# ScalarE multiplies the attention probabilities of groups two to four by their reciprocal sums, and the top-k search gets a tile of its own for the signed scores

## The chip, the cores and the metric

The kernel runs on the eight cores of one Trainium2 chip. Each core owns 128 rows of the second block's output (and 256 rows of the first block, since the second block's attention looks back one chunk); the cores share nothing but the memory they read. The metric is the device time of one execution in microseconds, taken from the slowest core, as the median of several runs.

## The reference, cut to what matters

Two transformer layers follow each other. The change lies in the attention of the first one, which picks 256 keys for each query by an index score and then runs a softmax over them:

```
s = einsum('bqhd,bkd->bqhk', qi, ki);  score = einsum('bqhk,bqh->bqk', relu(s), wi)
score = where(causal, score, -inf);  _, sel = top_k(score, 256)
logits = einsum('bqhd,bqkd->bqhk', q, c_sel) * ATTN_SCALE
p = softmax(where(valid, logits, -inf), axis=-1)
out = einsum('bqhk,bqkd->bqhd', p, c_sel)
```

There are 8 heads, 1040 tokens with the 16 meta tokens, and latents of width 128 that serve as keys and as values. Around it stand a projection of the input, a pooling branch, a convolution branch, three gates, an output projection and a gated MLP; the second layer follows with a windowed attention, a memory attention and its own gating.

## The kernel before

All five engines run a list of instructions written out in the code, with semaphores between them; nothing is scheduled automatically. Weights come in panels of 128x1024 numbers: SyncE loads a panel into `raw`, ScalarE casts it to `ring_hi` (L1018), GpSimd or VectorE subtracts to make `ring_lo` (L2051, L1408), and TensorE multiplies both halves with both halves of the activations, three matmuls for each product (`three`, L595).

**The search.** Instead of sorting, a threshold for the 256th score is built bit by bit, 31 rounds long, for two blocks of 128 queries at once. Block 0 (912 keys) is counted on VectorE (L1657), block 1 (1040 keys) on ScalarE with `Sign` (L1210). Before the search, the scores are multiplied in place by `turn_by`, which is 1 or -1 for each query (L1647). After it, `choose(b, step)` turns the scores of block b into an additive mask in eight steps; its step 1 multiplies the scores by `turn_by` again (L1699), which restores them. Block 0 is chosen before the attention, block 1 inside its first loop.

**The attention** has four groups, g = 0 to 3: query block 0 with heads 0 to 3 and 4 to 7, then block 1 with the same. `NCH[g]` chunks of 128 keys (8, 8, 9, 9; the last has 16 keys) are walked by r. Loop g does two things. It turns the probabilities of group g chunk by chunk with TensorE (`turn`, L786), splits them into `pt_hi` (ScalarE, `prob_high`, L1233) and `pt_lo` (VectorE, `prob_low`, L1765), and multiplies them with the latents (`weigh`, three matmuls of 512 columns). And it prepares the four heads of group g+1: `logits` on TensorE, `mask` on VectorE (adds the mask, takes the row maximum, L1743 to L1752), `exp` on ScalarE (with the row sum, L1225), and `probabilities` on VectorE (reciprocal of the row sum L1758, multiplication of the row L1760). In pass r the queues hold, one after the other:

```
TensorE : [filler], turn(g, r+2), logits(head r), weigh(g, r)
ScalarE : [filler's cast and gate], prob_high(g, r+2), exp(head r-1)
VectorE : [filler], prob_low(g, r+2), mask(head r), probabilities(head r-2), [choose(1, r) in loop 0]
```

`turn(g, r+2)` and `weigh(g, r)` wait for `pt_lo` of chunk r; `turn(g, 0)` waits for all four heads of group g; at the end of a loop ScalarE and VectorE read the result (`o_hi` L1256, `o_lo` L1792), which for loop 0 also waits for the mask of block 1. Fillers are dense products (gates and branch projections) put between the attention's matmuls: seven in loop 0, one each in loops 1, 2 and 3.

Of the kernel before, what the change touches and what calls it, by code (L numbers as in the profile page):

```python
# [218 lines left out]
def build(nc, I, out, rb_scratch):  # L219
    with ExitStack() as ctx:  # L220
# [83 lines left out]
        unseen = place("unseen", [P, sum(KEYS)], F32, XH + 8 * D)  # L304
        tested_2 = place("tested_2", [P, KEYS[1]], F32, KI)
# [131 lines left out]
        logit_full, mask_part, masked, nm_done, exp_done, inv_done, prob_done = (sem(n) for n in ("logit_full", "mask_part", "masked", "nm_done", "exp_done", "inv_done", "prob_done"))  # L437
# [50 lines left out]
        CH0 = [sum(NCH[:g]) for g in range(5)]  # L488

# [27 lines left out]
        with nc.Block() as block:  # L517
# [50 lines left out]
            def _(pe):  # L568
# [206 lines left out]
                def turn(g, r):  # L775
                    b, n = g // 2, CH0[g] + r
                    k = chunk_keys(b, r)
                    if r == 0:
                        pe.wait_ge(prob_done, 4 * g + 4)
                    if n == 0:  # L780
                        pe.wait_ge(tail_read, 1)
                        has_left(LAST_IN[1])
                    if n >= 2:
                        pe.wait_ge(ptlo_done, n - 1)
                    for h in range(4):
                        mm = pe.transpose(ps[0:k, n % 2, P * h:P * h + P], logit[:, g % 2, h, P * r:P * r + k], ident[:, :])  # L786
                    mm.then_inc(trans_full, 1)
# [216 lines left out]
            def _(act):  # L1004
# [201 lines left out]
                for i in range(TOP_BIT + 1):  # L1206

                    act.wait_ge(cand_done, i + 1)
                    act.wait_ge(signed, 2)
                    act.activation(part(tested, 1), part(score, 1), ACT.Sign, bias=of(cand, 1), accum_out=of(count, 1)).then_inc(lead_done, 1)  # L1210
                    prepare(min(PANEL_AT["cb", 0] + 1 + PACE * i // 10, PANEL_AT["wa", 3] + 2))
                    for key in beside(2 * i) + beside(2 * i + 1):
                        dense(key)
# [7 lines left out]
                def exp(n):  # L1221
                    g, h = divmod(n, 4)
                    nk = KEYS[g // 2]
                    act.wait_ge(nm_done, n + 1)
                    act.activation(logit[:, g % 2, h, 0:nk], logit[:, g % 2, h, 0:nk], ACT.Exp, bias=neg_max[:, g % 2, h:h + 1],  # L1225
                                   scale=ATTN_SCALE, accum_out=row_sum[:, g % 2, h:h + 1]).then_inc(exp_done, 1)

# [174 lines left out]
            def _(dve):  # L1402
# [243 lines left out]
                for b in range(2):  # L1646
                    dve.tensor_scalar(part(score, b), part(score, b), of(turn_by, b), None, ALU.mult).then_inc(signed, 1)  # L1647
# [5 lines left out]
                for i in range(TOP_BIT + 1):  # L1653
# [3 lines left out]
                    dve.tensor_scalar(part(tested, 0), part(score, 0), of(cand, 0), of(rank, 0), ALU.is_lt, ALU.add, accum_out=of(count, 0)).then_inc(count_done, 1)  # L1657
# [19 lines left out]
                def choose(b, step, tested, equal, prior):  # L1677
# [4 lines left out]
                    if step == 0 and b:  # L1682
# [6 lines left out]
                        dve.tensor_scalar(tested, x, of(below_cand, 1), of(rank, 1), ALU.is_le, ALU.add, accum_out=of(count, 1)).then_inc(done, 1)  # L1689
# [5 lines left out]
                    if step == 1:  # L1695
# [3 lines left out]
                        dve.tensor_scalar(x, x, of(turn_by, b), None, ALU.mult).then_inc(done, 1)  # L1699
                    if step == 2:  # L1700
                        dve.wait_ge(done, at + 2)
                        dve.tensor_scalar(tested, x, t, 0.0, ALU.is_gt, ALU.add, accum_out=of(seen, b)).then_inc(done, 1)
                    if step == 3:
# [5 lines left out]
                        dve.wait_ge(done, at + 3)  # L1709
                        dve.tensor_scalar(of(need, b), of(seen, b), -1.0, float(TOP_K), ALU.mult, ALU.add).then_inc(done, 1)  # L1710
                    if step == 4:

                        dve.wait_ge(done, at + 4)
                        dve.tensor_tensor_scan(prior, equal, equal, 0.0, ALU.add, ALU.max).then_inc(done, 1)
                    if step == 5:
                        dve.wait_ge(done, at + 6)
                        dve.scalar_tensor_tensor(out=equal, in0=prior, scalar=of(need, b), in1=equal, op0=ALU.is_le, op1=ALU.mult).then_inc(done, 1)
                    if step == 6:
                        dve.wait_ge(done, at + 7)
                        dve.scalar_tensor_tensor(out=x, in0=x, scalar=t, in1=equal, op0=ALU.is_gt, op1=ALU.add).then_inc(done, 1)  # L1720
                    if step == 7:
                        dve.wait_ge(done, at + 8)
# [31 lines left out]
                def probabilities(n):  # L1754
# [3 lines left out]
                    dve.reciprocal(inv_sum[:, g % 2, h:h + 1], row_sum[:, g % 2, h:h + 1]).then_inc(inv_done, 1)  # L1758
                    dve.wait_ge(inv_done, n + 1)
# [413 lines left out]
```

## Time and profile before

| | us |
|---|---|
| median of 3 runs | 670.82 (664.51 to 672.82) |
| profiled execution | 672.23 |
| its span on the slowest core (core 1) | 670.0 |
| spans of the eight cores | 655.7 to 670.0 |
| TensorE busy on core 1 | 626.8 |
| VectorE busy | 453.1 |
| ScalarE busy | 387.3 |
| GpSimd busy | 417.5 |

The span goes from the first to the last instruction; the 2.23 us between it and the profiled time lie around the span. A busy share is a mean over stages with different limits, and matmuls overlap, so a busy TensorE isn't one at its peak; what a stage is bound by is read from the waits inside that stage. In a row of the timeline, the bracket at the end says how long the engine had been idle before it and which instruction released it. A PEclk of 1.00 is the full granted TensorE clock.

### The profile page before, as it was taken

How to read it: one execution, taken by the hardware profiler on the slowest of the kernel's cores; microseconds unless marked ns; L12 is line 12 of the kernel's file. 1: busy time of each engine (PE TensorE's matmuls, PEld its weight loads, DVE VectorE, ACT ScalarE, POOL GpSimd, SP SyncE). 2: the span in 40 equal slices, each digit the busy share in tenths (PEclk: the TensorE clock that was granted, in tenths of full speed). 3: DMA queues.
4: the chain of work that ended last, by engine and by line, in shares of the span. 5: the costliest groups of instructions: out<-in, count | busy, mean ns of one | idle time of the engine just before them, and what ended most of it. 6: DMA issues, size and time to landing. Idle time of an engine off the chain costs nothing.

```text
span 670.0 us, 12156 instructions; the slowest of 8 cores (655.7 to 670.0 us)
## 1 busy us (share of the span) xinstructions
PE 626.8 (94%) x4632; PEld 591.4 (88%) x4632; DVE 453.1 (68%) x830; ACT 387.3 (58%) x644; POOL 417.5 (62%) x521
## 2 busy tenths in 40 slices
PE   2989999999999899998999999999999999988895
PEld 1889999999999899876899999999999999976683
DVE  3862898889878789877368765765766344436874
ACT  4763776577885546555466563543543654466762
POOL 1345899879994796510494664754655555755684
PEclk9989888888887899998999999999999999999979
DMA  8633344535555353204154458757955566646630
GB/s 262 228 95 95 95 120 133 157 111 177 161 153 170 112 156 96 65 0 126 52 170 161 156 189 261 218 173 167 340 180 142 154 206 189 198 151 222 210 108 32
DMA packets 29009, 103.69 MB, mean 155 GB/s; under 512 B 3332, under 2 KB 3976, under 8 KB 28824
## 3 DMA queue, kind: packets, MB, share of 16 engines
q1 hardware_dynamic: 28056, 99.72, 48.4%
q10 hardware_dynamic: 896, 3.21, 1.5%
q8 instruction: 37, 0.61, 0.4%
q14 instruction: 20, 0.16, 0.1%
HBM read 102.38 MB, written 0.53 MB: 154 GB/s over the span
## 4 chain that ended last, share of the span: by engine, by line
PE 71%; DVE 9%; POOL 6%; DMA 5%; ACT 5%; issue 2%; SPq 1%; POOLq 0%; DVEq 0%; ACTq 0%
PE ps L595 65%; POOL ring_lo L2051 4%; DMA raw<-in_panels 3%; PE ps L657 2%; PE ps L786 2%; ACT ring_hi L1018 2%; DMA raw_more<-in_panels 1%; POOL more_lo L2051 1%; PE ps L715 1%; DVE pt_lo L1765 1%; DMA x_rows<-in_x_rot 1%; DVE logit L1760 1%; DVE logit L1743 1%; DVE x_rows L1459 1%; DVE relu_s L1440 1%
## 5 line engine op out<-in xcount | busy, mean ns | idle before, releaser
L2051 POOL TENSOR_TENSOR ring_lo<-raw,ring_hi 128x256 fp32r<-128x256 f32 (+1 forms) x376 | 310.8, 860 | 166.8 <-ACT ring_hi L1018 166.6
L1018 ACT CAST ring_hi<-raw 128x1024 fp32r<-128x1024 f32 (+1 forms) x127 | 131.0, 1039 | 38.9 <-PE ps L595 30.8
L595 PE MATMUL ps<-xo_hi,ring_hi 128*128 128x256 f32 (+1 forms) x344 | 105.5, 307 | 1.3 <-ACT gate L1188 1.3
L595 PE MATMUL ps<-xo_lo,ring_hi 128*128 128x256 f32 (+1 forms) x344 | 103.9, 302 | 0.0
L595 PE MATMUL ps<-xo_hi,ring_lo 128*128 128x256 f32 (+1 forms) x344 | 103.7, 301 | 0.0
L595 PE MATMUL ps<-hn_hi,ring_hi 128*128 128x256 f32 x352 | 100.4, 285 | 1.2 <-POOL ring_lo L2051 0.9
L595 PE MATMUL ps<-hn_lo,ring_hi 128*128 128x256 f32 x352 | 99.6, 283 | 0.0
L595 PE MATMUL ps<-hn_hi,ring_lo 128*128 128x256 f32 x352 | 99.6, 283 | 0.0
L2051 POOL TENSOR_TENSOR ring_lo<-raw_more,ring_hi 128x256 fp32r<-128x256 f32 (+1 forms) x72 | 57.4, 828 | 43.4 <-ACT ring_hi L1018 43.4
L595 PEld LDWEIGHTS ps<-xo_hi,ring_hi 128*128 128x128 f32 x344 | 73.5, 214 | 4.7 <-issue 4.1
L595 PEld LDWEIGHTS ps<-xo_lo,ring_hi 128*128 128x128 f32 x344 | 73.6, 214 | 0.2
L595 PEld LDWEIGHTS ps<-xo_hi,ring_lo 128*128 128x128 f32 x344 | 73.7, 214 | 0.0
L595 PEld LDWEIGHTS ps<-hn_hi,ring_hi 128*128 128x128 f32 x352 | 67.5, 192 | 2.6 <-POOL ring_lo L2051 1.3
L595 PEld LDWEIGHTS ps<-hn_lo,ring_hi 128*128 128x128 f32 x352 | 67.5, 192 | 0.2 <-issue 0.2
L595 PEld LDWEIGHTS ps<-hn_hi,ring_lo 128*128 128x128 f32 x352 | 67.5, 192 | 0.0
L1408 DVE TENSOR_TENSOR ring_lo<-raw,ring_hi 128x1024 fp32r<-128x1024 f32 (+1 forms) x33 | 43.1, 1307 | 10.0 <-ACT ring_hi L1018 9.8
L595 PE MATMUL ps<-a_hi,ring_hi 128*128 128x256 f32 x176 | 49.8, 283 | 0.0
L595 PE MATMUL ps<-a_lo,ring_hi 128*128 128x256 f32 x176 | 49.8, 283 | 0.0
L595 PE MATMUL ps<-a_hi,ring_lo 128*128 128x256 f32 x176 | 49.8, 283 | 0.0
L1018 ACT CAST ring_hi<-raw_more 128x1024 fp32r<-128x1024 f32 (+1 forms) x33 | 33.3, 1021 | 20.3 <-PE ps L595 14.4
L1210 ACT ACTIVATE tested<-score,cand 128x1040 f32<-128x1040 f32 x31 | 36.1, 1164 | 11.2 <-DVE cand L1670 11.0
L1534 DVE SCALAR_TENSOR_TENSOR score<-relu_s,w_tok,score 128x456 f32<-128x456 f32 (+2 forms) x40 | 35.4, 884 | 6.6 <-ACT relu_s L1139 3.3
(431 smaller groups left out, 1708.1 us busy)
## 6 DMA issues: line engine op xcount, KB each, us to landing
raw<-in_panels SPq DMA_DIRECT2D x137, 512.0 KB, 3.7
raw_more<-in_panels SPq DMA_DIRECT2D x33, 512.0 KB, 4.7
x_rows<-in_x_rot ACTq DMA_DIRECT2D x4, 512.0 KB, 13.8
x_rows<-in_x_rot SPq DMA_DIRECT2D x4, 512.0 KB, 14.1
rows<-in_rows SPq DMA_DIRECT2D x1, 1538.0 KB, 10.0
raw_more<-in_panels SPq DMA_DIRECT2D x4, 384.0 KB, 4.1
raw<-in_panels SPq DMA_DIRECT2D x4, 384.0 KB, 3.7
mem_rows<-in_mem SPq DMA_DIRECT2D x2, 512.0 KB, 4.2
```

Source lines behind the costliest of these rows:

```text
L595: mm = pe.matmul(out_, a[x], b[y], start=first and i == 0, stop=last and i == 2)
L657: mm = pe.transpose(ps[:, 4 + c % 4, o:o + k], row[:, P * c:P * c + P], ident[0:k, 0:k])
L715: mm = pe.matmul(ps[:, 4 + r, 0:w], a[32 * r:32 * r + 32, hg, P * blk:P * blk + P], kk[32 * r:32 * r + 32, k0:k0 + w], start=i == 0, stop= ...
L786: mm = pe.transpose(ps[0:k, n % 2, P * h:P * h + P], logit[:, g % 2, h, P * r:P * r + k], ident[:, :])
L1018: act.copy(w_parts(p)[0], raw_of(p)).then_inc(whi_done, 1)
L1210: act.activation(part(tested, 1), part(score, 1), ACT.Sign, bias=of(cand, 1), accum_out=of(count, 1)).then_inc(lead_done, 1)
L1408: dve.tensor_tensor(lo, raw_of(p), hi, ALU.subtract).then_inc(wlo_dve, 1)
L1440: dve.tensor_tensor_reduce(squares_junk, x_rows[:, r, :], x_rows[:, r, :], 1.0, 0.0, ALU.mult, ALU.add, ss[:, r:r + 1]).then_inc(row_sq_dv ...
L1459: dve.tensor_scalar(own_rows[:, r - 7, :] if r >= 7 else x_rows[0:n, r, :], x_rows[0:n, r, :], rstd[0:n, r:r + 1], None, ALU.mult).then_in ...
L1534: dve.scalar_tensor_tensor(out=score[:, a:a + w], in0=relu_s[:, r, 0:w], scalar=w_tok[:, blk, h:h + 1], in1=score[:, a:a + w], op0=ALU.mul ...
L1743: o = dve.tensor_tensor_reduce(logit[:, g % 2, h, 0:main], flat(logits_bank(n), main), score[:, SC_AT[b]:SC_AT[b] + main], 1.0, SENT, ALU. ...
L2051: o = pool.tensor_tensor(lo[:, wide * j:wide * j + wide], src[:, wide * j:wide * j + wide], hi[:, wide * j:wide * j + wide], ALU.subtract)
```

## The change

Three things change. For the heads of groups one to three by number (the second to fourth group), VectorE computes only the reciprocal, and a new function `normalised` on ScalarE multiplies the row, in place, in the pass in which VectorE did it; `turn` waits for a new semaphore `prob_act` for these groups. In VectorE's pass, `probabilities` now stands ahead of `mask`. And the multiplication by `turn_by` ahead of the search writes to a new tile `signed_s`, from which the search reads, so that both multiplications back (step 1 of `choose`, one for each block) are dropped.

```diff
+        signed_s = place("signed_s", [P, sum(KEYS)], F32, XROWS + 24 * D)
...
+        def by_act(n):
+
+            return n >= 4
...
                     if r == 0:
-                        pe.wait_ge(prob_done, 4 * g + 4)
+                        pe.wait_ge(prob_done, 4)
+                        if g:
+                            pe.wait_ge(prob_act, 4 * g)
...
-                    act.activation(part(tested, 1), part(score, 1), ACT.Sign, bias=of(cand, 1), accum_out=of(count, 1)).then_inc(lead_done, 1)
+                    act.activation(part(tested, 1), part(signed_s, 1), ACT.Sign, bias=of(cand, 1), accum_out=of(count, 1)).then_inc(lead_done, 1)
...
+                def normalised(n):
+                    g, h = divmod(n, 4)
+                    nk = KEYS[g // 2]
+                    act.wait_ge(inv_done, n + 1)
+                    act.activation(logit[:, g % 2, h, 0:nk], logit[:, g % 2, h, 0:nk], ACT.Copy, scale=inv_sum[:, g % 2, h:h + 1]).then_inc(prob_act, 1)
...
                         if g < 3 and 1 <= r < 5:
                             exp(4 * (g + 1) + r - 1)
+                        if g < 3 and 2 <= r < 6:
+                            normalised(4 * (g + 1) + r - 2)
...
-                    dve.tensor_scalar(part(score, b), part(score, b), of(turn_by, b), None, ALU.mult).then_inc(signed, 1)
+                    dve.tensor_scalar(part(signed_s, b), part(score, b), of(turn_by, b), None, ALU.mult).then_inc(signed, 1)
...
-                        dve.tensor_scalar(x, x, of(turn_by, b), None, ALU.mult).then_inc(done, 1)
...
                     dve.reciprocal(inv_sum[:, g % 2, h:h + 1], row_sum[:, g % 2, h:h + 1]).then_inc(inv_done, 1)
+                    if by_act(n):
+                        return
...
+                        if g < 3 and 2 <= r < 6:
+                            probabilities(4 * (g + 1) + r - 2)
                         if g < 3 and r < 4:
                             mask(4 * (g + 1) + r)
-                        if g < 3 and 2 <= r < 6:
-                            probabilities(4 * (g + 1) + r - 2)
```

The order of TensorE and of GpSimd stays the same. On ScalarE, from the exponential of the last head of group 3 to the end of loop 2 (`pt_hi` is a cast of a turned chunk, `logit` the row of a head, `o_hi` the loop's result), there stood before:

```order
L1225 ACTIVATE logit,row_sum<-logit,neg_max 128x1040
L1233 CAST pt_hi<-ps 128x512
L1233 CAST pt_hi<-ps 16x512
L1256 CAST o_hi<-ps 128x4x128
L1233 CAST pt_hi<-ps 128x512 x5
```

and now:

```order
L1233 ACTIVATE logit,row_sum<-logit,neg_max 128x1040
L1240 ACTIVATE logit<-logit,inv_sum 128x1040
L1247 CAST pt_hi<-ps 128x512
L1240 ACTIVATE logit<-logit,inv_sum 128x1040
L1247 CAST pt_hi<-ps 16x512
L1272 CAST o_hi<-ps 128x4x128
L1247 CAST pt_hi<-ps 128x512 x5
```

The multiplications of the last two heads now stand ahead of the casts of the last two chunks. On VectorE, pass 3 and the first part of pass 4 of loop 2 (`pt_lo` is the low half of a turned chunk, the ISA rows are the masking of a head and of its last 16 keys with their row maxima) were before:

```order
L1765 TENSOR_TENSOR pt_lo<-ps,pt_hi 128x512
L1743 ISA logit,row_max<-ps,score 128x1024
L1743 ISA row_max 128x1
L1748 ISA logit,row_max<-tail_s,score,row_max 128x16
L1748 ISA row_max 128x1
L1752 TENSOR_SCALAR neg_max<-row_max 128x1
L1758 RECIPROCAL inv_sum<-row_sum 128x1
L1760 TENSOR_SCALAR logit<-logit,inv_sum 128x1040
L1765 TENSOR_TENSOR pt_lo<-ps,pt_hi 128x512
```

and are now:

```order
L1782 TENSOR_TENSOR pt_lo<-ps,pt_hi 128x512
L1773 RECIPROCAL inv_sum<-row_sum 128x1
L1758 ISA logit,row_max<-ps,score 128x1024
L1758 ISA row_max 128x1
L1763 ISA logit,row_max<-tail_s,score,row_max 128x16
L1763 ISA row_max 128x1
L1767 TENSOR_SCALAR neg_max<-row_max 128x1
L1782 TENSOR_TENSOR pt_lo<-ps,pt_hi 128x512
```

The multiplication of the row is gone from it, and the reciprocal has moved ahead of the masking, so that it follows the chunk's `pt_lo` at once.

## Rows read from the trace of the kernel before

**Rows 1.** Spans and mean granted TensorE clocks of cores

```profile
core 1: 670.0 us, clock 0.940
...
core 3: 655.7 us, clock 0.985
```

**Rows 2.** Stretches, core 1: length; busy PE, PEld, DVE, ACT, POOL; PEclk, DMA, GB/s

```profile
274.00:292.00 18.00, 16.25 (x89) 12.62 (x88) 15.36 (x38) 11.22 (x20) 3.91 (x6) 1.00 0.10 31
292.00:310.00 18.00, 16.87 (x100) 13.89 (x99) 14.49 (x37) 11.21 (x19) 2.82 (x4) 1.00 0.02 1
```

**Rows 3.** TensorE's timeline, core 1: loop 1, loop 2, start of loop 3

```profile
275.13 0.66 PE L786 MATMUL ps<-ident,logit 128*128 128x128 f32 x4 [0.29 <-DVE pt_lo L1765]
...
290.15 0.49 PE L595 MATMUL ps<-pt_hi,ck_hi 16*128 16x512 f32 x1 [0.49 <-DVE pt_lo L1765]
...
299.88 0.60 PE L786 MATMUL ps<-ident,logit 128*128 128x128 f32 x4
...
302.41 0.60 PE L786 MATMUL ps<-ident,logit 128*128 128x128 f32 x4
...
311.25 0.49 PE L595 MATMUL ps<-pt_hi,ck_hi 16*128 16x512 f32 x1 [0.49 <-DVE pt_lo L1765]
...
314.20 1.11 PE L786 MATMUL ps<-ident,logit 128*128 128x128 f32 x4 [0.98 <-DVE pt_lo L1765]
```

**Rows 4.** VectorE's timeline, core 1, passes 3 and 4 of loop 2

```profile
303.66 0.15 DVE L1758 RECIPROCAL inv_sum<-row_sum 128x1 f32<-128x1 f32 x1
303.85 0.76 DVE L1760 TENSOR_SCALAR logit<-logit,inv_sum 128x1040 f32<-128x1040 f32 x1
304.52 0.68 DVE L1765 TENSOR_TENSOR pt_lo<-ps,pt_hi 128x512 fp32r<-128x512 f32 x1
...
307.59 0.68 DVE L1765 TENSOR_TENSOR pt_lo<-ps,pt_hi 128x512 fp32r<-128x512 f32 x1
```

**Rows 5.** VectorE's timeline, core 1, end of loop 0

```profile
266.51 0.68 DVE L1765 TENSOR_TENSOR pt_lo<-ps,pt_hi 16x512 fp32r<-16x512 f32 x1 [0.23 <-ACT pt_hi L1233]
...
267.30 0.71 DVE L1760 TENSOR_SCALAR logit<-logit,inv_sum 128x912 f32<-128x912 f32 x1
...
273.79 0.69 DVE L1792 TENSOR_TENSOR o_lo<-ps,o_hi 128x512 fp32r<-128x512 f32 x1 [0.71 <-ACT o_hi L1256]
```

**Rows 6.** ScalarE's timeline, core 1, loops 1 and 2

```profile
281.62 1.17 ACT L1225 ACTIVATE logit<-logit,neg_max 128x1040 f32<-128x1040 f32 x1 [0.15 <-DVE neg_max L1752]
...
301.25 1.17 ACT L1225 ACTIVATE logit<-logit,neg_max 128x1040 f32<-128x1040 f32 x1 [0.15 <-DVE neg_max L1752]
...
306.85 1.16 ACT L1225 ACTIVATE logit<-logit,neg_max 128x1040 f32<-128x1040 f32 x1 [0.69 <-DVE neg_max L1752]
...
308.01 0.57 ACT L1233 CAST pt_hi<-ps 128x512 fp32r<-128x512 f32 x1
...
312.83 1.07 ACT L1233 CAST pt_hi<-ps 128x512 fp32r<-128x512 f32 x2
```

**Rows 7.** ScalarE by line: count, ns least/median/most, first and last start

```profile
L1149 ACT CAST c_hi<-c_sq x1: 1091/1091/1091, 72.8 to 72.8; 128x1040 fp32r<-128x1040 f32 x1
L1261 ACT ACTIVATE m_hi<-mix x8: 413/418/420, 335.2 to 356.7; 128x256 fp32r<-128x256 f32 x8
L1290 ACT ACTIVATE hn_hi<-xt,vec x8: 508/509/510, 359.3 to 380.7; 128x256 fp32r<-128x256 f32 x8
```

**Rows 8.** VectorE's timeline, core 1, choosing block 0 after the search

```profile
212.95 0.69 DVE L1699 TENSOR_SCALAR score<-score,turn_by 128x912 f32<-128x912 f32 x1
```

**Rows 9.** Who TensorE waits for, core 3, 195 to 335: total, times, longest

```profile
PE ps L595 <- DVE row_max L1743: 1.2, 1, 1.2
```

**Rows 10.** Turning matmuls by line, core 0, then core 1

```profile
L786 PE MATMUL ps<-ident,logit x136: 270/272/331, 236.6 to 324.4; 128*128 128x128 f32 x120, 128*16 128x128 f32 x16
L786 PE MATMUL ps<-ident,logit x136: 270/272/472, 236.4 to 325.6; 128*128 128x128 f32 x120, 128*16 128x128 f32 x16
```

**Rows 11.** Chain of waits after the attention, core 1

```profile
325.91 25.46 PE ps L595 x201
```

More of the change, by code:

```diff
@@ L304, in build @@
         unseen = place("unseen", [P, sum(KEYS)], F32, XH + 8 * D)
+        signed_s = place("signed_s", [P, sum(KEYS)], F32, XROWS + 24 * D)
+        assert 24 * D + 4 * sum(KEYS) <= 33 * D
         tested_2 = place("tested_2", [P, KEYS[1]], F32, KI)
@@ L436, in build @@
         msq_done, mem_step, mrt_done, mem_scaled = (sem(n) for n in ("msq_done", "mem_step", "mrt_done", "mem_scaled"))
-        logit_full, mask_part, masked, nm_done, exp_done, inv_done, prob_done = (sem(n) for n in ("logit_full", "mask_part", "masked", "nm_done", "exp_done", "inv_done", "prob_done"))
+        logit_full, mask_part, masked, nm_done, exp_done, inv_done, prob_done, prob_act = (sem(n) for n in ("logit_full", "mask_part", "masked", "nm_done", "exp_done", "inv_done", "prob_done", "prob_act"))
         trans_full, pthi_done, ptlo_done, pv_step, ohi_done, olo_done = (sem(n) for n in ("trans_full", "pthi_done", "ptlo_done", "pv_step", "ohi_done", "olo_done"))
@@ L1656, in _ @@
                     dve.wait_ge(cand_done, i + 1)
-                    dve.tensor_scalar(part(tested, 0), part(score, 0), of(cand, 0), of(rank, 0), ALU.is_lt, ALU.add, accum_out=of(count, 0)).then_inc(count_done, 1)
+                    dve.tensor_scalar(part(tested, 0), part(signed_s, 0), of(cand, 0), of(rank, 0), ALU.is_lt, ALU.add, accum_out=of(count, 0)).then_inc(count_done, 1)
                     after = 1 << (bit - 1) if bit else 0
@@ L1688, in choose @@
                         dve.wait_ge(done, 2)
-                        dve.tensor_scalar(tested, x, of(below_cand, 1), of(rank, 1), ALU.is_le, ALU.add, accum_out=of(count, 1)).then_inc(done, 1)
+                        dve.tensor_scalar(tested, part(signed_s, 1), of(below_cand, 1), of(rank, 1), ALU.is_le, ALU.add, accum_out=of(count, 1)).then_inc(done, 1)
                         dve.wait_ge(done, 3)
@@ L1698, in choose @@
                         dve.tensor_tensor(t, of(cand, b), of(sign, b), ALU.mult).then_inc(done, 1)
-                        dve.tensor_scalar(x, x, of(turn_by, b), None, ALU.mult).then_inc(done, 1)
                     if step == 2:
-                        dve.wait_ge(done, at + 2)
+                        dve.wait_ge(done, at + 1)
                         dve.tensor_scalar(tested, x, t, 0.0, ALU.is_gt, ALU.add, accum_out=of(seen, b)).then_inc(done, 1)
@@ L1708, in choose @@
                         dve.tensor_scalar(equal, x, t, None, ALU.is_equal).then_inc(done, 1)
-                        dve.wait_ge(done, at + 3)
+                        dve.wait_ge(done, at + 2)
                         dve.tensor_scalar(of(need, b), of(seen, b), -1.0, float(TOP_K), ALU.mult, ALU.add).then_inc(done, 1)
                     if step == 4:
-                        dve.wait_ge(done, at + 4)
+                        dve.wait_ge(done, at + 3)
                         dve.tensor_tensor_scan(prior, equal, equal, 0.0, ALU.add, ALU.max).then_inc(done, 1)
                     if step == 5:
-                        dve.wait_ge(done, at + 6)
+                        dve.wait_ge(done, at + 5)
                         dve.scalar_tensor_tensor(out=equal, in0=prior, scalar=of(need, b), in1=equal, op0=ALU.is_le, op1=ALU.mult).then_inc(done, 1)
                     if step == 6:
-                        dve.wait_ge(done, at + 7)
+                        dve.wait_ge(done, at + 6)
                         dve.scalar_tensor_tensor(out=x, in0=x, scalar=t, in1=equal, op0=ALU.is_gt, op1=ALU.add).then_inc(done, 1)
                     if step == 7:
-                        dve.wait_ge(done, at + 8)
+                        dve.wait_ge(done, at + 7)
                         dve.wait_ge(mask_load, 16)
```

## The prediction

> **What bounds the kernel now.** I read the spans of the cores first: core 1 ends last, after 670.0 us, at a mean granted clock of 0.940, where core 3 has 0.985 and takes 655.7 [rows 1]. What the change gives or costs has to be read on core 1. Then the stretches of the attention on that core: in loop 1 (274 to 292) TensorE is idle for 18.00 - 16.25 = 1.75 us, and in loop 2 (292 to 310) for 18.00 - 16.87 = 1.13 us [rows 2]. That is small, and it caps what a lighter VectorE can return. TensorE's timeline says where it lies and behind what: 0.29 us at the start of loop 1, 0.49 us ahead of the last chunk of loops 1 and 2 (in loop 2 that lies behind 310), 0.98 us in loop 3, each time released by `pt_lo` on VectorE [rows 3]. Together 1.75 + 1.13 + 0.49 + 0.98 = 4.3 us.
>
> Why is `pt_lo` late? In pass 3 of loop 2 VectorE starts a `pt_lo` at 304.52 and the next at 307.59 [rows 4]: 3.07 us a pass, in which it also masks one head and finishes another (reciprocal 0.19 us and multiplication 0.67 us from start to next start). TensorE turns a chunk at 299.88 and the next at 302.41, so it needs 2.53 us for such a pass [rows 3]. So in loops 1 and 2 VectorE is the slowest of the three engines, and the change takes 0.67 us a pass away from it. The question is what ScalarE, which gets that work, has left.
>
> **The change, part by part.**
>
> *The dropped multiplications by `turn_by`.* The one for block 0 is 0.69 us on VectorE between the search and the first masking [rows 8]. On core 3 TensorE waits 1.2 us behind that masking [rows 9], and such a core gains up to 0.69 us. On core 1 TensorE doesn't wait for the masking there at all: its dense products and the gates between them last until the masks are done. I take 0 on the core that ends last. The one for block 1 lies inside loop 0, where VectorE catches up at every chunk, since each `pt_lo` waits for ScalarE's cast (the last one after 0.23 us idle [rows 5]): 0 as well. The search itself reads another tile of the same shape: 0.
>
> *The end of loop 0.* After the last `pt_lo` at 266.51 VectorE multiplies the last head (0.71 us), ends the choosing of block 1, and only then can `o_hi` and `o_lo` run, at 273.79 [rows 5]. TensorE waits 0.29 us for the chunk behind them [rows 3]. Without the multiplication this ends about 0.6 us earlier, and the whole wait goes, with about 0.1 us of restart: **-0.4 us**. Bounds: 0 and -0.6.
>
> *The multiplication on ScalarE.* Nothing in this trace multiplies a row of 1040 by a column on ScalarE, so I bound it. From below: the plain cast of 1040 takes 1.09 us [rows 7]. From above: the exponential of the same row, with a column as bias and a sum read out, starts at 306.85 and the next instruction starts at 308.01, 1.16 us a slot [rows 6]. What a column costs shows at 256: with one 0.508, without 0.413 us [rows 7], so 1.09 + 0.095 = 1.19 us for one alone. Two casts of a chunk in a row take 1.07 us where one alone takes 0.57, so a cast has a slot of 0.50 and neighbours overlap by 0.07 us or a little more [rows 6]. That makes **1.10 us a slot**; bounds 0.99 and 1.16.
>
> The Trainium skill gives this price too ("ScalarE: Activation LUTs", "What ACT_TABLE_LOAD costs"): 280 ns plus 0.833 ns for each element with one column operand, neighbours overlapping by 93 ns. An estimate from that is 1.05 us a slot, which would make the sum below 0.4 us smaller. The same page ("Rules for kernel authors") says to multiply on VectorE and not on ScalarE, which speaks against this change; the rows agree, 0.76 us there against 1.1 to 1.2 here.
>
> *ScalarE's pass.* In passes 2, 3 and 4 of loops 1 and 2 ScalarE now does an exponential (1.16), a multiplication (1.10) and a cast `pt_hi` (0.50): 2.76 us. TensorE takes 2.53, and VectorE falls to 3.07 - 0.67 = 2.40. **So the bound doesn't go to TensorE, it goes to ScalarE.** What stands behind each multiplication on ScalarE is the cast of the next chunk, for which `pt_lo`, `turn` and `weigh` wait, and in pass 5 the last multiplication itself waits for a reciprocal that VectorE does only after the `pt_lo` of that pass.
>
> Loop 1, step by step. The exponential of the second head started at 281.62 [rows 6]; with the 0.4 us from loop 0 it starts at 281.22. ScalarE then runs without a pause: 3 x 2.76 = 8.28, to 289.50, and the cast of chunk 7 is done 0.1 later. `pt_lo` takes 0.68 [rows 4], so `weigh` of chunk 7 can start at 290.35, against 290.15 before [rows 3]. And the reciprocal of the last head follows that `pt_lo` (0.60 to its slot's end, 0.15 for itself, 0.08 for hand-overs), so ScalarE multiplies that head from 290.4 to 291.6. `weigh` of chunk 7 took 0.9 us to 291.04, where `turn(2, 0)` began; now `turn(2, 0)` begins at 291.65: **+0.6 us** at the start of loop 2, the 0.4 us included.
>
> Loop 2. The exponential that started at 301.25 [rows 6] starts at 301.85, and three passes end at 310.13. Cast done 310.23, then the slot of `pt_lo` and the reciprocal, 0.83 again: the last multiplication starts at 311.06. Loop 2 has one chunk more, and its cast stands behind that multiplication: 311.06 + 1.10 = 312.16, cast 0.57, `pt_lo` 0.68, hand-overs 0.08, so `weigh` of chunk 8 starts at 313.5 where it started at 311.25 [rows 3]: **+2.2 us** in all. Loop 3 has no heads to prepare and keeps its length.
>
> *After the attention* TensorE runs 25 us without a wait [rows 11], and DMA was nearly idle in loop 2 (0.02 [rows 2]) because its buffers were full, so loads move with the consumers. I let the whole 2.2 us through.
>
> **Sum.** 672.23 for the profiled execution, of which 670.0 is span, plus 2.2 gives 674.4. That execution lies 1.4 us above the median of the runs, so against the median: 670.82 + 2.2 = **673.0 us**. Eight multiplications stand on this chain, so the bounds of their price are 8 x -0.11 = -0.9 and 8 x +0.06 = +0.5; with those of loop 0 that is +1.1 to +3.1, or 671.9 to 673.9.
>
> **The rivals.**
>
> *The clock falls once more (slower).* On core 1 the turning matmul at 314.20 takes 1.11 us, behind 0.98 us of idle time, and the same four matmuls take 0.60 at 299.88 and 302.41 [rows 3]: for some 3 us the clock is at the lower of its two levels, 1.2 instead of 2.4 GHz. Core 0 has the same waits and no such fall (longest turning matmul 331 ns against 472), and its attention lasts 324.4 - 236.6 = 87.8 us against 89.2 [rows 10]. So a fall costs 1.4 us, and the same idle time brings it on one core and not on the other. The change makes the idle time longer: at the end of loop 1 by the 0.4 us that its start gains and the 0.6 us that its end loses, about 2.5 instead of 1.75 - 0.29 = 1.46, and at the end of loop 2 by 1.6 more. If core 1 falls twice: 673.0 + 1.4 = 674.4. It decides from the point where the waits at the end of loop 1 also bring a fall. The Trainium skill ("TensorE: Matmul & The Clock Gate", "Part 1: The HAM clock gate") says the clock is set by how busy the engine was just before; the trace agrees as far as the fall follows on waits.
>
> *ScalarE keeps up (faster).* If the multiplication costs ScalarE less than 0.87 us a slot, its pass is under TensorE's 2.53, and the waits of loops 1 and 2 shrink instead of growing. With the 0.4 us of loop 0 alone this is 670.4; if all 4.3 us of waits went, 666.5, and with the fall of the clock gone too, 665.1. Against it: every row of 1040 on ScalarE costs 1.09 us or more.
>
> *The loss is taken up later.* If a DMA or GpSimd sets the pace of the MLP behind the attention, its panels come at their own time and the 2.2 us vanish: 670.8. For it speaks that DMA was idle in loop 2; against it that it was idle because nothing was freed, and that TensorE runs 25 us without a wait.
>
> **How the numbers follow.** Forecast as summed 0.45, a further fall of the clock 0.27, ScalarE keeps up 0.18, taken up later 0.10. The predicted time is that of the first, 673.0. The cases with their bounds cover 670.4 to 675.3, but for the far end of the faster one; the runs of the kernel before spread from 664.51 to 672.82 around 670.82, so the median of a few runs can lie 2 us or so to either side, and the faster case reaches to 666.5: range 667.0 to 676.5. A difference of 2%, 13.4 us, is about what a measurement of this kernel can tell from no change; no case comes near it. Faster by over 2%: 0.02, within 2%: 0.95, slower by over 2%: 0.03.
>
> **What would show it.** In the changed kernel's profile: the multiplication at about 1.15 us; ScalarE without idle time between the exponential of the second head and the cast of chunk 7 in loops 1 and 2; TensorE's waits there longer, with `pt_lo` behind ScalarE's cast instead of VectorE's own queue; the 0.29 us at the start of loop 1 gone; loop 3 starting later against loop 0 by about 2 us; the time from first to last turning matmul at 87.8 + 2.2 = 90.0 us without a fall of the clock and 91.4 with one. I am wrong if the waits shrink, if that multiplication takes under 0.95 us, or if loops 1 and 2 get shorter.

## The result and the profile after

The changed kernel takes 670.21 us (median of 20 runs) and the kernel before, run beside it, 667.55 us. The ratio is **1.0061, with an interval of 1.0036 to 1.0087**: 4.1 us slower (2.4 to 5.8). The prediction was a median of 673.0, which is 2.2 us above the 670.82 known then. The direction, the engine and the place were right; the size, 2.2 us, is at the lower end of what was measured. Of the 18 runs behind the ratio, six have two cores at a mean granted clock of 0.93 to 0.94 and take 675.7 to 678.2 us, while the other twelve have a mean of 669.6, which is 2.3 us above the mean of 667.2 of the 17 runs of the kernel before under 670 us, so that the change costs 2.3 to 4.1 us.

One number misleads at first. The profiled execution of the changed kernel has a shorter span on its slowest core than that of the kernel before [rows 1].

```profile
core 0: 661.8 us, clock 0.978
core 1: 666.5 us, clock 0.978
...
core 3: 666.4 us, clock 0.975
```

The clock beside it says why: cores 0 and 1 of the kernel before were at a mean of 0.94, and these are at 0.98. A stretch of one profile says what that is, and where: on core 1 of the kernel before, ahead of the attention, the granted clock was 0.81 from 222 to 234 us, and core 0 shows the same. The other six cores ran the same program without it (means of 0.98 and above), so it is no mark of the kernel. So I compare the attention alone, from the first to the last turning matmul. For cores 0, 1 and 2 of the changed kernel that line reads (count, shortest, median and longest in ns, first and last start):

```profile
L794 PE MATMUL ps<-ident,logit x136: 270/272/475, 224.7 to 319.3; 128*128 128x128 f32 x120, 128*16 128x128 f32 x16
L794 PE MATMUL ps<-ident,logit x136: 270/272/477, 230.5 to 323.8; 128*128 128x128 f32 x120, 128*16 128x128 f32 x16
L794 PE MATMUL ps<-ident,logit x136: 270/272/477, 225.0 to 316.8; 128*128 128x128 f32 x120, 128*16 128x128 f32 x16
```

The attention lasts 94.6, 93.3 and 91.8 us there, where cores 0 and 1 had 87.8 and 89.2 before [rows 10]. Over all eight cores the mean went from 88.7 to 93.3, +4.6 us, and what lies behind the last turning matmul stayed (343.0 and 342.9 on the mean). The loss is inside the attention, and nothing behind it takes it up.

TensorE's timeline of the changed kernel on core 1, in which the bracket is the idle time and what ended it, answers to [rows 3]:

```profile
264.98 1.09 PE L794 MATMUL ps<-ident,logit 128*128 128x128 f32 x8
...
268.75 0.60 PE L794 MATMUL ps<-ident,logit 128*128 128x128 f32 x4
...
284.08 0.49 PE L601 MATMUL ps<-pt_hi,ck_hi 16*128 16x512 f32 x1 [1.69 <-DVE pt_lo L1782]
...
285.39 1.94 PE L794 MATMUL ps<-ident,logit 128*128 128x128 f32 x8 [0.35 <-issue]
...
305.90 0.50 PE L601 MATMUL ps<-pt_hi,ck_hi 128*128 128x512 f32 x1 [1.37 <-DVE pt_lo L1782]
...
308.35 0.50 PE L601 MATMUL ps<-pt_hi,ck_hi 16*128 16x512 f32 x1 [1.48 <-DVE pt_lo L1782]
...
309.43 1.97 PE L794 MATMUL ps<-ident,logit 128*128 128x128 f32 x8
...
311.95 1.12 PE L794 MATMUL ps<-ident,logit 128*128 128x128 f32 x4 [0.55 <-DVE pt_lo L1782]
```

The wait at the start of loop 1 (0.29) is gone. The last chunk of loop 1 now comes after a wait of 1.69 us, and the last two of loop 2 after 1.37 and 1.48. And the first eight turning matmuls of loops 2 and 3 take 1.94 and 1.97 us, where those of loop 1 take 1.09. `pt_lo` is named as the releaser; ScalarE's timeline for loop 1 shows who keeps `pt_lo` waiting (L1233 the exponential, L1240 the new multiplication, L1247 the cast):

```profile
275.18 1.17 ACT L1233 ACTIVATE logit<-logit,neg_max 128x1040 f32<-128x1040 f32 x1 [0.15 <-DVE neg_max L1767]
...
276.35 1.15 ACT L1240 ACTIVATE logit<-logit,inv_sum 128x1040 f32<-128x1040 f32 x1
277.40 0.56 ACT L1247 CAST pt_hi<-ps 128x512 fp32r<-128x512 f32 x1
277.87 1.17 ACT L1233 ACTIVATE logit<-logit,neg_max 128x1040 f32<-128x1040 f32 x1
...
280.08 0.57 ACT L1247 CAST pt_hi<-ps 128x512 fp32r<-128x512 f32 x1
...
282.76 0.56 ACT L1247 CAST pt_hi<-ps 16x512 fp32r<-16x512 f32 x1
284.13 1.16 ACT L1240 ACTIVATE logit<-logit,inv_sum 128x1040 f32<-128x1040 f32 x1 [0.81 <-DVE inv_sum L1773]
```

ScalarE has no idle time from 275.18 to the end of the last cast; its pass is 280.08 - 277.40 = 2.68 us. VectorE, which went from one `pt_lo` to the next without a pause in pass 3 before [rows 4], now waits for ScalarE's cast in each pass:

```profile
278.00 0.69 DVE L1782 TENSOR_TENSOR pt_lo<-ps,pt_hi 128x512 fp32r<-128x512 f32 x1 [0.33 <-ACT pt_hi L1247]
...
280.68 0.69 DVE L1782 TENSOR_TENSOR pt_lo<-ps,pt_hi 128x512 fp32r<-128x512 f32 x1 [0.32 <-ACT pt_hi L1247]
...
283.35 0.68 DVE L1782 TENSOR_TENSOR pt_lo<-ps,pt_hi 16x512 fp32r<-16x512 f32 x1 [1.91 <-ACT pt_hi L1247]
```

The rest is in TensorE's clock. In stretches of 6 us of core 1 (length; busy PE, PEld, DVE, ACT, POOL; PEclk, DMA share, GB/s):

```profile
282.00:288.00 6.00, 3.95 (x18) 3.12 (x17) 2.15 (x5) 4.17 (x7) 0.00 (x0) 0.75 0.00 0
...
306.00:312.00 6.00, 3.97 (x15) 2.48 (x15) 2.06 (x3) 3.31 (x5) 0.00 (x0) 0.75 0.81 316
312.00:318.00 6.00, 6.00 (x28) 5.21 (x29) 2.76 (x4) 2.50 (x5) 0.00 (x0) 0.69 0.01 3
```

The granted clock falls twice: at the start of loop 2 and, for longer, at the start of loop 3. Counting such stretches below 0.98 on all cores, the kernel before has a fall at the start of loop 2 on one core and at the start of loop 3 on four; the changed kernel has them on seven and on eight.

### The profile page after: what moved, and what is told of

The parts are those of the page before. It is cut to its first block, busy times and chain, and to the rows that moved or that the text cites. A ratio compares the mean times of both kernels' runs of the same rounds, so it can differ in the third digit from the quotient of the medians.

```text
span 666.5 us, 12154 instructions; the slowest of 8 cores (659.5 to 666.5 us)
## 1 busy us (share of the span) xinstructions
PE 614.0 (92%) x4632; PEld 577.4 (87%) x4632; DVE 440.0 (66%) x816; ACT 399.4 (60%) x656; POOL 416.9 (63%) x521
## 4 chain that ended last, share of the span: by engine, by line
PE 58%; ACT 6%; POOL 5%; DVE 5%; issue 4%; DMA 1%; POOLq 0%; DVEq 0%; SPq 0%; ACTq 0%
PE ps L601 55%; POOL ring_lo L2068 4%; PE ps L794 2%; DMA raw<-in_panels 1%; ACT logit L1233 1%; ACT ring_hi L1026 1%; ACT pt_hi L1247 1%; ACT tested L1218 1%; POOL more_lo L2068 1%; DVE logit L1758 1%; ACT p L1374 0%; POOL early_lo L2068 0%; DVE pt_lo L1782 0%; DVE cv L1604 0%; ACT logit L1240 0%
## 5 line engine op out<-in xcount | busy, mean ns | idle before, releaser
L601 PE MATMUL ps<-xo_hi,ring_hi 128*128 128x256 f32 (+1 forms) x344 | 100.2, 291 | 7.9 <-POOL ring_lo L2068 5.1
L601 PE MATMUL ps<-xo_lo,ring_hi 128*128 128x256 f32 (+1 forms) x344 | 98.0, 285 | 0.0
L601 PE MATMUL ps<-xo_hi,ring_lo 128*128 128x256 f32 (+1 forms) x344 | 97.9, 284 | 0.0
L601 PEld LDWEIGHTS ps<-xo_hi,ring_hi 128*128 128x128 f32 x344 | 65.9, 192 | 12.2 <-POOL ring_lo L2068 6.5
L601 PEld LDWEIGHTS ps<-xo_lo,ring_hi 128*128 128x128 f32 x344 | 65.9, 191 | 0.2
L601 PEld LDWEIGHTS ps<-xo_hi,ring_lo 128*128 128x128 f32 x344 | 65.9, 192 | 0.0
L1218 ACT ACTIVATE tested<-signed_s,cand 128x1040 f32<-128x1040 f32 x31 | 36.1, 1164 | 12.8 <-DVE cand L1686 12.2
L1782 DVE TENSOR_TENSOR pt_lo<-ps,pt_hi 128x512 fp32r<-128x512 f32 (+1 forms) x34 | 23.2, 688 | 25.5 <-ACT pt_hi L1247 25.5
```

What stands on the lines that cost most here:

```text
L601: mm = pe.matmul(out_, a[x], b[y], start=first and i == 0, stop=last and i == 2)
L1218: act.activation(part(tested, 1), part(signed_s, 1), ACT.Sign, bias=of(cand, 1), accum_out=of(count, 1)).then_inc(lead_done, 1)
L1782: dve.tensor_tensor(pt_lo[0:k, n % 3, :], ps[0:k, n % 2, :], pt_hi[0:k, n % 3, :], ALU.subtract).then_inc(ptlo_done, 1)
```

## The experiments

Two theories for the missing part, 2 us by the ratio, stood against each other. *ScalarE alone*: its pass costs the whole loss, about 4 us by the ratio, and the falls are a sign of it. *ScalarE and the clock*: the pass costs under 2 us, and the longer waits bring the clock down, which costs the rest. A third suspect was the tile for the signed scores. All kernels that were timed ran in turn with the kernel before on the same chip.

**The two halves of the change, apart.** `signed_only` is the kernel before with the new tile, `scale_only` the changed kernel without it:

```diff
  signed_only (against the kernel before)
+        signed_s = place("signed_s", [P, sum(KEYS)], F32, XROWS + 24 * D)
...
-                        dve.tensor_scalar(x, x, of(turn_by, b), None, ALU.mult).then_inc(done, 1)
...
  scale_only (against the changed kernel)
-        signed_s = place("signed_s", [P, sum(KEYS)], F32, XROWS + 24 * D)
...
+                        dve.tensor_scalar(x, x, of(turn_by, b), None, ALU.mult).then_inc(done, 1)
```

> The kernel before with the tile for the signed scores alone; every multiplication of the probabilities stays on VectorE. If ScalarE's longer pass in loops 1 and 2 (and the clock that falls behind it) is the whole loss, this costs nothing: 0 to -0.7 us against the kernel before, since block 1 is chosen 0.7 us earlier inside loop 0. The rival, that part of the loss comes from the search on the new tile or from the shifted choosing, expects +1 us or more.

> The changed kernel with the scores signed in place and turned back, as before the change; ScalarE still multiplies the heads of groups two to four. ScalarE's pass as the cause expects the whole loss, +4 to +4.5 us against the kernel before. The rival, that the signed tile has a share in the loss, expects 1 us or more less than the changed kernel's +4.

Measured: `signed_only` 667.42 us, ratio 0.9964 (0.9935 to 0.9994); `scale_only` 671.86 us, ratio 1.0065 (1.0027 to 1.0102). The whole loss is ScalarE's multiplication (with the order of VectorE that goes with it), and the tile costs nothing. Whether it gains is not settled: the first run says 0.4 to 4.3 us, while the second has the same ratio as the full change. In the profiles, the attention of `scale_only` takes 94.4 us on the mean, 1.1 more than with the tile, but with the same waits on core 1 (1.69, 1.37 and 1.48 us): there it is the falls of the clock that last longer, and what the tile has to do with that stays open. The 0.29 us at the start of loop 1 tells where the gain at the end of loop 0 comes from: it is still there with the tile alone (0.31 on core 1) and gone in `scale_only`. On core 3, the only one without a fall of the clock, `signed_only`'s attention takes the 87.8 us of the cores without a fall in the kernel before (on the mean of its eight cores it takes 89.6):

```profile
L788 PE MATMUL ps<-ident,logit x136: 270/272/329, 232.3 to 320.1; 128*128 128x128 f32 x120, 128*16 128x128 f32 x16
```

**The multiplication on ScalarE where there is room.** In `scale_g1` ScalarE multiplies the second group only, inside loop 0:

```diff
-            return n >= 4
+            return 4 <= n < 8
...
-                        if g < 3 and 2 <= r < 6:
+                        if g < 3 and 2 <= r < 6 and by_act(4 * (g + 1) + r - 2):
                             normalised(4 * (g + 1) + r - 2)
...
```

> The changed kernel with only the heads of the second group (inside loop 0) on ScalarE; those of the third and fourth group go back to VectorE, which multiplies them right behind the reciprocal. If what counts is that ScalarE has no time left in loops 1 and 2, whose TensorE passes are 2.53 us, then loop 0, which TensorE's seven fillers make longer, has room: -0.4 us (0 to -1.0) against the kernel before, no wait at the start of loop 1, loops 1 and 2 about as before. The rival, that each multiplication on ScalarE costs its excess over VectorE wherever it stands, expects a third of the loss: +1.4 us.

Measured: 667.29 us, ratio 0.9984 (0.9957 to 1.0011). The rival's +1.4 us lies outside. The wait at the start of loop 1 is gone, as expected. Loops 1 and 2 aren't quite as before: with the multiplication ahead of the masking, the waits on core 1 are 0.66 and 0.91 us in loop 1 and 0.66, 0.58 and 0.50 in loop 2, and the clock falls at the start of loop 2 on all eight cores; the attention takes 89.0 to 89.1 us on six and 92.1 to 92.2 on two that have both falls. At 1.4 us for the one fall, an estimate without it is 87.6. So four multiplications of 1.05 us on ScalarE (the row of 912) cost nothing that this run can show where TensorE has its own fillers to do.

**The waits filled with idle products.** `busy_wait` leaves the changed kernel's schedule as it is and gives TensorE matmuls whose result nobody reads, in the three waits:

```diff
+                SPARE = {(1, 7): 6, (2, 7): 5, (2, 8): 5}
+                def spare(g, count):
+                    n = 4 * (g + 2)
+                    pe.wait_ge(masked, n - 1)
+                    for i in range(count):
+                        pe.matmul(ps[:, logits_bank(n), 0:BANK], c_hi[:, 0:P], c_hi[:, 0:BANK], start=True, stop=True)
...
+                        if (g, r) in SPARE:
+                            spare(g, SPARE[g, r])
                         weigh(g, r)
```

> The changed kernel with 16 idle products of TensorE (their result is never read) in the waits at the end of loop 1 (6) and loop 2 (5 and 5); nothing else starts earlier. The clock theory: the granted clock no longer falls at the starts of loops 2 and 3, no turning matmul takes longer than 331 ns, the span from the first to the last turning matmul shrinks from 93.3 to about 90.5 us, and the time is 2.8 us below the changed kernel's, about +1.3 us against the kernel before. The rival, that ScalarE's pass alone makes the whole loss, expects the changed kernel's time, +4 us or a little more.

Measured: 665.66 us, ratio 0.9969 (0.9935 to 1.0002), against 1.0061 for the changed kernel. TensorE does 16 products more and the kernel is faster. On core 1 the end of loop 1 and the starts of loops 2 and 3 read (L813 are the idle products):

```profile
283.80 1.54 PE L813 MATMUL ps<-c_hi 128*128 128x512 f32 x6
285.65 0.50 PE L601 MATMUL ps<-pt_hi,ck_hi 16*128 16x512 f32 x1 [0.31 <-DVE pt_lo L1792]
...
286.97 1.07 PE L794 MATMUL ps<-ident,logit 128*128 128x128 f32 x8 [0.35 <-issue]
...
309.38 1.09 PE L794 MATMUL ps<-ident,logit 128*128 128x128 f32 x8
```

Eight turning matmuls take 1.07 and 1.09 us where they took 1.94 and 1.97, and the line of all turning matmuls, on core 1 and on core 2, the only one that still has a fall (at the start of loop 3), is:

```profile
L794 PE MATMUL ps<-ident,logit x136: 270/272/330, 232.1 to 321.5; 128*128 128x128 f32 x120, 128*16 128x128 f32 x16
L794 PE MATMUL ps<-ident,logit x136: 270/272/476, 228.9 to 319.8; 128*128 128x128 f32 x120, 128*16 128x128 f32 x16
```

That is 89.4 us on seven cores. It parts the two causes: **ScalarE's pass costs 89.4 - 87.8 = 1.6 us, and the two falls cost 93.3 - 89.4 = 3.9 us** on the mean of the cores. I had expected 90.5 us, since I had priced both falls at 1.4, and a time 1.3 us above the kernel before, which lies outside the interval (-4.3 to +0.1). The gain in time against the changed kernel is 0.92% of 668, 6.1 us by the two ratios, with some 2.8 us of uncertainty either way; the 3.9 of the attention is inside that, and so is the 3.4 between the mean of 669.6 above and the 666.2 of the 12 runs of `busy_wait`.

**One wait at a time.** Two kernels, of one execution each, keep the idle products in one place only:

```diff
  busy_loop1 (against busy_wait)
-                SPARE = {(1, 7): 6, (2, 7): 5, (2, 8): 5}
+                SPARE = {(1, 7): 6}
  busy_loop2 (against busy_wait)
-                SPARE = {(1, 7): 6, (2, 7): 5, (2, 8): 5}
+                SPARE = {(2, 7): 5, (2, 8): 5}
```

> The changed kernel with idle products in the wait at the end of loop 1 alone (6). The clock theory, told apart by place: no fall at the start of loop 2, the one at the start of loop 3 stays on most cores; the attention at 89.4 us plus what the later fall costs, about 91.8 us. If the two places aren't apart (a fall later is brought on by the earlier one), both go and it is 89.4.

> The changed kernel with idle products in the waits at the end of loop 2 alone (5 and 5). By place: the fall at the start of loop 2 stays on most cores and the later one goes; the attention at 89.4 + 1.4 = 90.8 us. The rival, one fall that brings on the other, expects both to stay, 93.2.

The places are apart. `busy_loop1` has no fall at the start of loop 2 and one at the start of loop 3 on all eight cores, and its attention takes 91.3 to 92.2 us; `busy_loop2` has it the other way round, with 90.8 to 91.0 on four cores and 92.1 on four. (The two single executions took 667.50 and 668.87 us.) On core 6 of the first and core 7 of the second:

```profile
L794 PE MATMUL ps<-ident,logit x136: 270/272/476, 223.9 to 315.2; 128*128 128x128 f32 x120, 128*16 128x128 f32 x16
```

```profile
L794 PE MATMUL ps<-ident,logit x136: 270/272/447, 229.5 to 320.3; 128*128 128x128 f32 x120, 128*16 128x128 f32 x16
```

Against the 89.4 us without a fall, the one behind loop 1 costs 1.4 us (2.7 on four cores) and the one behind loop 2, where two waits stand close together, 1.9 to 2.8.

**The same in the kernel before.** `busy_before` puts 2, 2 and 4 idle products into its waits; `fill3` (with the new tile) covers loop 3's wait with work that is there anyway:

```diff
  busy_before (against the kernel before)
+                SPARE = {(1, 7): 2, (2, 8): 2, (3, 0): 4}
...
+                        if (g, r) in SPARE:
+                            spare(g, SPARE[g, r])
  fill3 (against signed_only)
-FILL_AT = [(0, r) for r in range(7)] + [(1, 0), (2, 0), (3, 3)]
+FILL_AT = [(0, r) for r in range(7)] + [(1, 0), (2, 0), (3, 0)]
```

> The kernel before with 8 idle products of TensorE (their result is never read) in its waits: 2 at the end of loop 1, 2 at the end of loop 2, 4 in the wait of loop 3; nothing else is changed. The clock theory: the attention at 87.8 us on all eight cores, where five of eight had 89.2 to 89.4; 1.0 to 1.4 us below the kernel before. The rival, that the falls don't follow the waits, expects the same time and falls on most cores.

> The kernel before with the tile for the signed scores, and the filler of loop 3 moved from pass 3 to pass 0, where TensorE waits 0.98 us for the first chunk's low half. If the falls of the clock at the start of loop 3 come from that wait: no fall on any core, the attention at 87.8 - 1.0 = 86.8 us on all eight, the time 2 to 4 us below the kernel before. The rival, that the falls come from the shorter waits ahead of it or from elsewhere, expects falls on most cores still and about 1 us less than the signed tile alone.

`busy_before`: 667.39 us, ratio 0.9996 (0.9971 to 1.0021). The attention did what the clock theory expects, 87.7 to 88.0 us on seven cores; core 3 had a fall at the start of loop 2 and 89.5. But the interval of the time holds both the -1.0 to -1.4 us that I expected and no change at all. The mean over the cores fell by 0.7 us only (88.7 to 88.0), and that is the better measure: the slowest core is mostly one that came late to the attention (the first turning matmul starts between 224.5 and 235.3 us in this run), so the number of falls it has is chance. The mean span of all eight cores over the runs compared fell by 1.4 us (660.96 to 659.52), which does fit the clock theory. I should have expected the mean, not the gain of one core.

`fill3`: 665.18 us, ratio 0.9969 (0.9951 to 0.9988), 0.8 to 3.3 us below the kernel before. The gain overlaps the 2 to 4 us that I expected, but the other half of the expectation missed: no core has a fall at the start of loop 3, but six have one at the start of loop 2, where the kernel before had one. Core 0 is free of them, core 1 isn't (its granted clock from 282 to 288 us is 0.72):

```profile
L788 PE MATMUL ps<-ident,logit x136: 270/272/329, 224.9 to 311.6; 128*128 128x128 f32 x120, 128*16 128x128 f32 x16
L788 PE MATMUL ps<-ident,logit x136: 270/272/475, 229.4 to 317.5; 128*128 128x128 f32 x120, 128*16 128x128 f32 x16
```

Core 1 has the same waits there as the kernel before, 0.97 and 0.48 us. So waits of that size bring a fall on some cores and in some executions and not in others; what decides it stays open. The only slightly longer 0.66 and 0.91 us of `scale_g1` brought 8 of 8, and 1.69, 1.37 and 1.48 us, as in the changed kernel, 15 of 16.

**Each engine's work where it has room.** `split` gives ScalarE the first two heads of each group only. VectorE, which masks no head after pass 3, keeps the last two:

```diff
-            return n >= 4
+            return n >= 4 and n % 4 < 2
...
-                        pe.wait_ge(prob_done, 4)
-                        if g:
-                            pe.wait_ge(prob_act, 4 * g)
+                        by_scalar = sum(by_act(m) for m in range(4 * g + 4))
+                        pe.wait_ge(prob_done, 4 * g + 4 - by_scalar)
+                        if by_scalar:
+                            pe.wait_ge(prob_act, by_scalar)
...
-                        if g < 3 and 2 <= r < 6:
+                        if g < 3 and 2 <= r < 6 and by_act(4 * (g + 1) + r - 2):
                             normalised(4 * (g + 1) + r - 2)
```

> The changed kernel with only the first two heads of groups two to four on ScalarE; the last two are multiplied on VectorE right behind their reciprocal. If the loss is a matter of which engine has room in which pass, then ScalarE is over TensorE's 2.53 us in passes 2 and 3 by 0.15 us each (2.68) and under it in pass 4, and VectorE, which masks no head from pass 4 on, has about 1.5 us there: the waits of loops 1 and 2 shrink to some 0.8 us each, against 1.46 and 1.62 before and 1.7 and 2.85 with the change, the attention lasts about 86 to 86.5 us without a fall of the clock, and the time is 1.5 to 3.5 us below the kernel before. The rival, that a multiplication on ScalarE costs wherever it stands, expects half the loss, +2 us.

Measured: 665.71 us, ratio 0.9970 (0.9947 to 0.9993). Without a fall the attention takes 86.4 to 86.5 us, as worked out; five cores have falls all the same (88.0 to 89.6). On cores 4 and 2:

```profile
L795 PE MATMUL ps<-ident,logit x136: 270/272/330, 230.1 to 316.6; 128*128 128x128 f32 x120, 128*16 128x128 f32 x16
L795 PE MATMUL ps<-ident,logit x136: 270/272/421, 224.3 to 313.9; 128*128 128x128 f32 x120, 128*16 128x128 f32 x16
```

The waits on core 4 are 0.65 us in loop 1 and 0.33 and 0.49 in loop 2. The 0.30 us at the start of loop 1 is back, since the last head of group two is again VectorE's. Against the tile alone, which `split` contains, the attention without a fall is 87.8 - 86.5 = 1.3 us shorter. VectorE's new order alone doesn't give that: `scale_g1` has it too, and the estimate there was 87.6. The times of `split` and of the tile alone (0.9970 and 0.9964) can't be told apart.

**What the runs point to.** `split_fill3` joins `split` with the moved filler, and `split_fill3_busy` fills its remaining waits with 2, 1 and 2 idle products:

```diff
  split_fill3 (against split)
-FILL_AT = [(0, r) for r in range(7)] + [(1, 0), (2, 0), (3, 3)]
+FILL_AT = [(0, r) for r in range(7)] + [(1, 0), (2, 0), (3, 0)]
  split_fill3_busy (against split_fill3)
+                SPARE = {(1, 7): 2, (2, 7): 1, (2, 8): 2}
```

> Both of the other two: two heads of each group on ScalarE, and loop 3's filler in its pass 0. If ScalarE's room and the clock are what counts, the two gains add: attention about 85 to 85.5 us on every core, 3 to 5 us below the kernel before. The rival expects no more than the better of the two alone.

> Two heads of each group on ScalarE, loop 3's filler in its pass 0, and 5 idle products in the waits that are left (2, 1 and 2). The clock theory: no fall on any core where four of eight had one, the attention at 85.3 us on all, and 0 to 1.5 us below the kernel without them, 4 to 6 us below the kernel before. The rival, that those falls don't follow the waits, expects no difference.

`split_fill3`: 664.16 us, ratio 0.9944 (0.9921 to 0.9968); 85.2 to 85.3 us of attention on four cores, 86.8 to 86.9 on the four with a fall at the start of loop 2. `split_fill3_busy`: 663.37 us, ratio 0.9894 (0.9837 to 0.9951), of seven runs beside runs of the kernel before that were wide apart. The two kernels' own difference is 0.8 us, but they were timed on two chips and their runs scatter by more than that, so whether the idle products gain time here is not shown; the falls did go. Its attention takes 85.1 to 85.3 us on all eight cores, without a fall. On core 0 the two waits that are left of loops 1 and 2 are small, and the longest turning matmul is 329 ns:

```profile
264.68 0.66 PE L795 MATMUL ps<-ident,logit 128*128 128x128 f32 x4 [0.29 <-DVE pt_lo L1793]
...
279.01 0.49 PE L601 MATMUL ps<-pt_hi,ck_hi 16*128 16x512 f32 x1 [0.18 <-DVE pt_lo L1793]
```

```profile
L795 PE MATMUL ps<-ident,logit x136: 270/273/329, 226.0 to 311.2; 128*128 128x128 f32 x120, 128*16 128x128 f32 x16
```

Both beat the kernel before and the changed one; against `fill3`, the attention without a fall is 86.7 - 85.3 = 1.4 us shorter, which is again what the two heads on ScalarE give; the intervals of the times of `split_fill3` and `fill3` overlap.

## Why the prediction was right, and where it was too small

*What bounds it.* Right. VectorE was the slowest of three engines in loops 1 and 2, the change took it off the path, and the path went to ScalarE and not to TensorE.

*The dropped multiplications, taken as 0.* `scale_only` and the full change have the same ratio, which is 0; `signed_only` says that it gains 0.4 us or more. The lower end that I gave, -0.69, fits both.

*The end of loop 0, -0.4 us.* Right: the wait at the start of loop 1 is gone and the four matmuls behind it take 0.60 instead of 0.66 us. `scale_only` has it, `signed_only` doesn't, so it is the moved multiplication that pays it.

*The price of the multiplication, 1.10 us a slot.* Too high by 0.05. ScalarE's next cast starts 277.40 - 276.35 = 1.05 us after it. The Trainium skill's price ("ScalarE: Activation LUTs", "What ACT_TABLE_LOAD costs": 280 ns, 0.833 ns for each element, 93 ns of overlap) gave 1.05, and the trace agrees. I had it and took my own bound from the rows, 1.10, instead.

*ScalarE's pass, 2.76 us.* It is 2.68, with the multiplication at 1.05 and the cast's slot at 0.47 instead of 0.50. Three passes in each loop make 0.5 us less in all. The shifts follow: from the first turning matmul to the start of loop 2 it is 286.97 - 232.1 = 54.9 us in `busy_wait`, where [rows 10] and the start of `turn(2, 0)` at 291.04 give 54.6: +0.3, and I had +0.6. Loop 2 lasts 309.38 - 286.97 = 22.4 us, against 312.14 - 291.04 = 21.1 us between the same starts on core 1 before, which are these:

```profile
291.04 1.09 PE L786 MATMUL ps<-ident,logit 128*128 128x128 f32 x8
...
312.14 1.09 PE L786 MATMUL ps<-ident,logit 128*128 128x128 f32 x8
```

That is +1.3, and I had +1.6. **Together +1.6 us instead of +2.2**, and 89.4 us of attention without a fall where I had forecast 90.0.

*The sum.* The step that failed is the one that let this be all. I had seen the fall of the clock at 314.20 [rows 3], priced it at 1.4 us from cores 0 and 1 [rows 10], named the wait at the end of loop 1 as the one that could bring another, and gave that case 0.27 as a rival, on the ground that the same waits brought a fall on one core and not on the next. But the change doesn't leave the same waits, as I had worked out myself (2.5 us instead of 1.46 at the end of loop 1): 1.69 us at the end of loop 1, and 1.37 and 1.48 a chunk apart at the end of loop 2. The runs put 3.9 us on the falls, against 0.9 in the profile of the kernel before (88.7 - 87.8), so the term that I set at 0 measured **+3.0 us**, and the rival itself was sized too small, since the fall behind loop 2 lasts longer than the one that I had priced. 1.6 + 3.0 = 4.6 us is the whole change of the attention's mean between these two profiles. They are one execution each, and the falls vary: `signed_only`, with the waits of the kernel before, has 1.8 us of them (89.6 - 87.8), against which the term would be +2.1. So the forecast of +2.2 us has two errors, a pass sized 0.6 too long and 2 to 3 us of falls left out, and where it lies close to the lower end of the measured 2.3 to 4.1 us, that is in part luck.

The Trainium skill says as much of the falls ("TensorE: Matmul & The Clock Gate", "Part 1: The HAM clock gate"): the clock follows how busy the engine was just before. `busy_wait` agrees, and turns it round: 16 products that nobody needs buy back 3.7 us of attention (93.3 - 89.6 on the mean). By that rule the further falls were the likelier case.

*After the attention.* Right: 343.0 us before and 342.9 after, so nothing is taken up later.

*Faster, because ScalarE keeps up.* It fell with the first row: 1.05 us is above the 0.87 that it needed. The page "ScalarE: Activation LUTs" of the Trainium skill says to multiply on VectorE ("Rules for kernel authors"). The full change agrees; `split` differs, since there six multiplications on ScalarE, four of them in passes where VectorE was the late engine, make the attention without a fall 1.3 us shorter.

## What to carry to other kernels

When work moves to an engine that looks idle, add up that engine's own pass first, and move only as much as it can catch up with before the stage ends. Here ScalarE's pass with a multiplication is 2.68 us against TensorE's 2.53, in `split` as in the changed kernel: with two heads of four on ScalarE there are two such passes in a loop, and it pays; with four heads the delay reaches the last chunk, and it doesn't. A wait of TensorE costs more than its length where it lowers the granted clock for the matmuls behind it: price each longer wait with that, and cover it with work that has to be done anyway, or with idle products where there is none. Compare profiles stage by stage: the span of the profiled execution fell by 3.5 us here while the kernel became 2.3 to 4.1 us slower.

## What I had not expected of the hardware

The same pattern of waits (0.97 and 0.49 us at the end of loop 1) lowered the clock on one core of eight in the kernel before, on five in `signed_only` and on six in `fill3`, though nothing ahead of it differs but the tile for the signed scores. The cores of one execution run the same program, so whether a wait of this size brings a fall is not a property of the kernel alone; whether the tile has a share in it stays open. And a fall isn't of one size: behind the same waits at the end of loop 1, `signed_only` lost 1.6 us on three cores (89.4 against 87.8) and 3.1 on two (90.9).
